# One decoder step on one core: halving the rotary products on GpSimd before VectorE sums them

## The chip, the core and the metric

The kernel runs on one core of a Trainium2 chip. A core has five engines that run their own instruction streams and meet at semaphores: TensorE (PE: matmuls, PEld: its weight loads), VectorE (DVE), ScalarE (ACT), GpSimd (POOL) and SyncE (SP, which here only starts DMAs). The metric is the device time of one execution in microseconds. Three runs of the kernel before took 2207.08, 2211.56 and 2211.88 us, median 2211.56. One execution was profiled: 2210.82 us, of which the span from the first to the last instruction is 2209.0 us. The rows below come from it.

## The reference, cut to what matters

The program is one layer of a decoder, in fp32, for a prompt of 1024 tokens and for eight decode tokens, each with a cache of 8192 positions. The part that the change touches is the attention of the decode tokens over their caches. A cached position t has a latent of 256 numbers (ckv) and one rotated key of 32 numbers (kpe), shared by the eight heads:

```
k_nope = ckv @ w_uk                      # 8 heads x 64
k      = rms_norm([k_nope, kpe])         # kpe the same for all heads
s[h,t] = q[h] . k[t,h] * scale           # then softmax over t, and p @ ckv
```

A score has therefore a part from the latent, a rotary part sum_d q_pe[h,d] * kpe[t,d] over d = 0..31, and a division by the key's norm. The change is in how the sum over those 32 products is formed.

## The kernel before, in words

After the input projections and the prompt's attention, `cache_and_merge` (from line 1401) goes through the eight decode tokens one after another. The work for one token is called a sequence here (b = 0 to 7). Its 8192 positions are 64 tiles of 128 (positions on partitions), taken two at a time: 32 pairs, n = 0 to 31. All engines have a loop over the same pairs, written out by hand in program order; semaphores that only count up tie them together. There is no planner.

For pair n TensorE transposes the two latent tiles (L1744), ScalarE keeps a rounded copy hi of them (L1919) and VectorE the rest lo (L2101), and TensorE multiplies hi and lo with the two parts of the weights, 12 matmuls of 128x512 (L1768). ScalarE squares the result (L2016) and copies the raw scores out of it (L2017); VectorE sums the squares per head (L2220). Only then may TensorE write that bank again: `keys` waits for `scored`, which L2017 counts.

The rotary part runs beside that. In `product` (line 1624) GpSimd multiplies the keys of two tiles with the token's rotated query, 2 tiles x 8 heads x 32 = 512 products per partition, into one of two buffers, `products[u % 2]`; it waits until VectorE has read the product before the last (`product_read`). In `rotary_scores` (line 2223) VectorE sums each 32 of them, two pairs later (PRODUCT_LAG = 2): in slot n of its loop it does lo of pair n, one sum of squares, other small work, then the rotary sum of pair n - 2, the other sum of squares, and in every fourth slot a sum for the rotary norm (L2230).

GpSimd has more to do in the same loop, in program order behind the product of its pair. It starts the gathers of the next sequence's chunks from the paged cache (`gather`, L1398, two indirect DMAs per chunk): chunks 0 and 1 at n = 20, then one each at n = 22, 23, 25, 27, 28 and 30 (GATHER_AT, line 1382). In sequence 0 it also gathers that sequence's own later chunks, ahead of the product at n = 4, 8, 12, 16 and 20. And it finishes the previous sequence: `tail_mean` at n = 1 (L1646, L1648), `tail_raw` at 2, `tail_norm` at 4, `tail_scale` and `tail_own` at 5, `tail_shift` at 13. ScalarE takes the result of `tail_mean` in `guess_norms` (L2028, L2030), which stands in its own loop at n = 3, between hi of pair 3 and the squares of pair 2. A `step` on GpSimd (class Steps, line 96) lets an instruction count a semaphore and makes GpSimd wait for it before it goes on.

At n = 18 TensorE weighs the latents of the previous sequence with its probabilities (`weigh`, L1780, 7.44 us), and VectorE refreshes the weights for the next one at n = 17 to 25 (L2076, L2084, L2090). In the last sequence VectorE and ScalarE split W_o for the next stage instead (L1949, L2135), from n = 19 on. After the sequences come the output projection, the gated MLP and the down projection, which the change does not touch.

Of the kernel before, what the change touches and what calls it, by code (L numbers as in the profile page):

```python
# [12 lines left out]
ALU = mybir.AluOpType  # L13
ACT = mybir.ActivationFunctionType
AX = mybir.AxisListType


P = 128
# [12 lines left out]
NH, DN, DR, DV = 8, 64, 32, 64  # L31
DH = DN + DR
HR = DR // 2
# [1367 lines left out]
def cache_and_merge(nc, io, keep):  # L1401

    START, PACE = 36, 7
    with ExitStack() as stack:
# [39 lines left out]
        raw, rot, ss = (cells[:, :, cut[n]:cut[n + 1]].rearrange("p a (t h) -> p a t h", h=NH) for n in range(3))  # L1444
# [7 lines left out]
        products = [c.at(f"product{n}", [P, 2 * NH, DR], F32, at) for n, at in enumerate((product_at, squares_at + 4 * 8 * DR))]  # L1452
        q_row = [c.at("q_row_even", [P, NH * DR], F32, small)[:], keep.q_row_odd[:]]
# [34 lines left out]
        product_made = keep.product_made = c.sem("product_made")  # L1488
        product_read = c.sem("product_read")
# [123 lines left out]
        def _(pool):  # L1613
# [8 lines left out]
            step = Steps(pool, pool_step)  # L1622

            def product(b, u):

                par, k, made = b % 2, 2 * (u % 4), b * PAIRS + u
                if u == 0:
                    pool.wait_ge(q_in[par], 16 * (b // 2 + 1))
                if u % 4 == 0:
                    pool.wait_ge(slot_in[par * CHUNKS + u // 4], 32 * (b // 2 + 1))  # L1630
                if made >= 2:
                    pool.wait_ge(product_read, made - 1)
                keys = kpe[:, (b * CHUNKS + u // 4) % RING, k * DR:(k + 2) * DR].rearrange("p (k d) -> p k d", d=DR)
                nc.gpsimd.tensor_tensor(products[u % 2][:].rearrange("p (k h) d -> p k h d", h=NH),  # L1634
                                        keys.unsqueeze(2).to_broadcast([P, 2, NH, DR]),
                                        q_row[par].rearrange("p (h d) -> p h d", d=DR).unsqueeze(1)
                                        .to_broadcast([P, 2, NH, DR]), ALU.mult).then_inc(product_made, 1)

            def tail_mean(b, a=0, z=TILES):

# [38 lines left out]
            def sequence(par, b, r):  # L1679
                for n in range(PAIRS):  # L1680
                    if b == 0 and n % 4 == 0 and 4 <= n < 4 * (CHUNKS - 2):
                        pool.wait_ge(summed, 2 * n)
                        gather(nc, io, keep, 0, (n // 4 + 2,))
                    product(b, n)
                    if b >= 1:
                        if n == MEAN_AT:
# [382 lines left out]
        def _(dve):  # L2069
# [25 lines left out]
            def sequence(par, b, r):  # L2095
                later = b > 0
                for n in range(PAIRS):
# [22 lines left out]
                    if n >= PRODUCT_LAG:  # L2120
                        rotary_scores(par, b, n - PRODUCT_LAG)
                    elif later:
                        rotary_scores(1 - par, b - 1, PAIRS - PRODUCT_LAG + n)
# [98 lines left out]

            def rotary_scores(par, b, u):
                dve.wait_ge(product_made, b * PAIRS + u + 1)
                nc.vector.tensor_reduce(rot[:, par, 2 * u:2 * u + 2, :].rearrange("p t h -> p (t h)"), products[u % 2][:],  # L2225
                                        AX.X, ALU.add).then_inc(product_read, 1)

            def rotary_sums(par, b, n):
                dve.wait_ge(kpe_squared, b * CHUNKS + n + 1)
# [28 lines left out]
            step = Steps(dve, dve_step)  # L2258
# [3 lines left out]
            for u in range(PAIRS - PRODUCT_LAG, PAIRS):  # L2262
                rotary_scores(1, NB - 1, u)
# [611 lines left out]
```

## Time and profile before

| | |
|---|---|
| runs | 2207.08, 2211.56, 2211.88 us, median 2211.56 |
| profiled execution | 2210.82 us, span 2209.0 us |
| mean granted TensorE clock | 0.993 |
| TensorE / VectorE / ScalarE / GpSimd busy | 98% / 69% / 44% / 32% of the span |

The cache attention lies between about 412 and 1304 us of the span. Times in rows are microseconds from the span's start, means of one instruction are nanoseconds. In a timeline row the bracket at the end says how long the engine was idle before and what released it; "x2" merges two instructions in a row into one row. TensorE's matmuls overlap, so two of them have starts 0.23 us apart although each lasts 0.39. Spans of GpSimd are rough; the distance between two starts is more to be trusted there.

### The profile page before, as it was taken

The page shows a single profiled execution, that of the slowest core. Times are in us where ns is not written, and L with a number is a line of the kernel's source. Part 1 is how long each engine was busy: PE and PEld are TensorE (multiplying, and loading weights), DVE is VectorE, ACT ScalarE, POOL GpSimd, SP SyncE. Part 2 cuts the span into 40 slices and gives each one's busy share as a digit, 9 for nine tenths or more (in the row PEclk, how much of TensorE's full clock was granted, in tenths as well). Part 3 has the DMA queues.
Part 4 walks back from the last instruction along what each step waited for, and adds up shares of the span by engine and source line. Part 5 has one row for each costly group of instructions (what it writes and reads, how often), then busy time and mean ns, then how long its engine had stood idle before and what let it go on. Part 6 is the DMA issues. An engine that isn't in the chain of part 4 may idle for free.

```text
span 2209.0 us, 33857 instructions
## 1 busy us (share of the span) xinstructions
PE 2155.2 (98%) x12537; PEld 1801.5 (82%) x12537; DVE 1530.3 (69%) x2353; ACT 972.2 (44%) x2273; POOL 702.2 (32%) x765
## 2 busy tenths in 40 slices
PE   8998899999999999999999989999999999999999
PEld 7987566788787878787878767799999999977776
DVE  4447676688787878787878785666767677654345
ACT  4445566556565656565656553312111111233333
POOL 1554211367474747474747352100000000000000
PEclk9999999999999999999999999999999999999999
DMA  5210100243131313131314032221111111044353
GB/s 163 66 29 1 61 16 20 84 141 124 66 115 59 121 53 128 48 132 46 134 43 149 25 129 96 78 75 44 47 47 47 47 47 44 23 174 148 132 188 125
DMA packets 95811, 183.20 MB, mean 83 GB/s; under 512 B 9416, under 2 KB 65568, under 8 KB 87311
## 3 DMA queue, kind: packets, MB, share of 16 engines
q1 hardware_dynamic: 79933, 96.53, 13.3%
q0 software_dynamic: 15744, 84.93, 11.3%
q8 instruction: 79, 1.29, 0.2%
q14 instruction: 55, 0.45, 0.1%
HBM read 167.39 MB, written 14.36 MB: 82 GB/s over the span
## 4 chain that ended last, share of the span: by engine, by line
PE 77%; DVE 3%; ACT 0%; issue 0%; DMA 0%; POOL 0%; SPq 0%; ACTq 0%; DVEq 0%; POOLq 0%
PE ca_banks L1768 31%; PE ca_banks L2376 22%; PE ca_banks L2649 11%; PE ca_banks L1744 5%; PE ca_banks L1828 4%; PE ca_banks L1780 3%; PE ca_banks L2625 0%; DVE ca_cells L2225 0%; DVE ca_cells L2220 0%; DVE ca_lo L2101 0%; PE ca_banks L1859 0%; DVE ca_room L2487 0%; DVE ca_down_lo L2689 0%; DMA ca_x<-in_x_prompt 0%; ACT ca_down_hi L2680 0%
## 5 line engine op out<-in xcount | busy, mean ns | idle before, releaser
L2016 ACT ACTIVATE ca_banks<-ca_banks 128x512 f32<-128x512 f32 x512 | 298.2, 582 | 324.1 <-PE ca_banks L1768 319.6
L1768 PE MATMUL ca_banks<-cache_w_hi,ca_hi 128*128 128x512 f32 x1024 | 427.6, 418 | 6.5 <-DVE ca_lo L2101 5.6
L2220 DVE TENSOR_REDUCE ca_cells<-ca_banks 128x8 f32<-128x512 f32 x512 | 352.3, 688 | 87.9 <-ACT ca_banks L2016 72.7
L1768 PE MATMUL ca_banks<-cache_w_lo,ca_hi 128*128 128x512 f32 x1024 | 403.0, 394 | 0.0
L1768 PE MATMUL ca_banks<-cache_w_hi,ca_lo 128*128 128x512 f32 x1024 | 401.3, 392 | 0.0
L1768 PEld LDWEIGHTS ca_banks<-cache_w_hi,ca_lo 128*128 128x128 f32 x1024 | 193.1, 189 | 46.5
L1768 PEld LDWEIGHTS ca_banks<-cache_w_hi,ca_hi 128*128 128x128 f32 x1024 | 192.9, 188 | 44.7 <-DVE ca_lo L2101 10.4
L1768 PEld LDWEIGHTS ca_banks<-cache_w_lo,ca_hi 128*128 128x128 f32 x1024 | 193.6, 189 | 32.3
L1634 POOL TENSOR_TENSOR ca_product<-cache_kpe,attn_q_row_odd 128x512 f32<-128x512 f32 x128 | 164.7, 1290 | 171.4 <-DVE ca_cells L2225 169.9
L2101 DVE TENSOR_TENSOR ca_lo<-ca_banks,ca_hi 128x512 fp32r<-128x512 f32 x256 | 175.0, 684 | 56.7 <-ACT ca_hi L1919 56.2
L1634 POOL TENSOR_TENSOR ca_product<-cache_kpe,ca_q_row_even 128x512 f32<-128x512 f32 x128 | 164.7, 1293 | 130.6 <-DVE ca_cells L2225 129.3
L1919 ACT ACTIVATE ca_hi<-ca_banks 128x512 fp32r<-128x512 f32 x256 | 154.5, 604 | 55.7 <-PE ca_banks L1744 55.7
L2225 DVE TENSOR_REDUCE ca_cells<-ca_product 128x16 f32<-128x512 f32 x256 | 172.9, 676 | 2.9 <-POOL ca_product L1634 2.9
L2572 POOL DMA_DIRECT2D out_new_conv_prompt<-ca_y x1 | 0.6, 612 | 542.3 <-ACT ca_y L2663 542.3
L2487 DVE RECIPROCAL ca_room<-ca_room 128x1032 f32<-128x1032 f32 x22 | 145.3, 6603 | 0.8
L2689 DVE TENSOR_TENSOR ca_down_lo<-ca_down_raw,ca_down_hi 128x1024 fp32r<-128x1024 f32 x44 | 53.9, 1225 | 97.0 <-ACT ca_down_hi L2680 97.0
L2421 ACT ACTIVATE ca_room<-ca_banks 128x1032 f32<-128x1032 f32 x22 | 22.8, 1036 | 219.9 <-PE ca_banks L2376 219.9
L2649 PE MATMUL ca_banks<-ca_down_hi,ca_g_hi 128*128 128x512 f32 x352 | 113.9, 405 | 2.2 <-DVE ca_gT L2490 1.9
L2376 PE MATMUL ca_banks<-mlp_h_hi,ca_gate_hi 128*128 128x344 f32 x528 | 113.4, 321 | 0.6 <-DVE mlp_h_lo L2185 0.6
L2376 PE MATMUL ca_banks<-mlp_h_lo,ca_gate_hi 128*128 128x344 f32 x528 | 113.3, 320 | 0.0
L2376 PE MATMUL ca_banks<-mlp_h_hi,ca_gate_lo 128*128 128x344 f32 x528 | 112.7, 319 | 0.0
L2376 PE MATMUL ca_banks<-mlp_h_hi,ca_up_hi 128*128 128x344 f32 x528 | 112.2, 321 | 0.0
(400 smaller groups left out, 4323.3 us busy)
## 6 DMA issues: line engine op xcount, KB each, us to landing
ca_down_raw<-in_w_down SPq DMA_DIRECT2D x44, 512.0 KB, 3.3
keep_w_uv<-in_w_gate SPq DMA_DIRECT2D x22, 512.0 KB, 3.8
ca_up_raw<-in_w_up SPq DMA_DIRECT2D x22, 512.0 KB, 3.6
keep_ctx<-in_w_down SPq DMA_DIRECT2D x22, 512.0 KB, 3.7
late_room<-in_x_prompt SPq DMA_DIRECT2D x8, 512.0 KB, 3.6
ca_m<-mixed_scratch SPq DMA_DIRECT2D x8, 512.0 KB, 5.3
ca_w_raw<-in_w_o SPq DMA_DIRECT2D x16, 256.0 KB, 2.5
ca_x<-in_x_prompt SPq DMA_DIRECT2D x8, 512.0 KB
```

The lines of the kernel that those rows point to most:

```text
L1634: nc.gpsimd.tensor_tensor(products[u % 2][:].rearrange("p (k h) d -> p k h d", h=NH), keys.unsqueeze(2).to_broadcast([P, 2, NH, DR]), q_ro ...
L1744: last = nc.tensor.transpose(TT[:, n % 2, (2 * t + ck) * P:(2 * t + ck + 1) * P], src, keep.ident[:])
L1768: last = nc.tensor.matmul(KK[:, t, :], x[:, n % 2, t, ck, :], w[:, par, ck, :], start=(m == 0), stop=(m == 5))
L1828: last = nc.tensor.matmul(OUT[0:n, a, g, :], h[:, k, 0:n], w[:, k, g * 512:(g + 1) * 512], start=(k == 4 * a and q == 0), stop=(k == 4 * a ...
L1919: nc.scalar.activation(hi[:, n % 2], TT[:, n % 2, :].rearrange("p (t c k) -> p t c k", t=2, c=2), ACT.Copy).then_inc(hi_done, 1)
L2016: nc.scalar.activation(SQ[:, t, :], KK[:, t, :], ACT.Square).then_inc(squared, 1)
L2101: nc.vector.tensor_tensor(lo[:, n % 2], TT[:, n % 2, :].rearrange("p (t c k) -> p t c k", t=2, c=2), hi[:, n % 2].bitcast(F32), ALU.subtra ...
L2220: nc.vector.tensor_reduce(ss[:, par, 2 * n + t, :], SQ[:, t, :].rearrange("p (h d) -> p h d", d=DN), AX.X, ALU.add).then_inc(summed, 1)
L2225: nc.vector.tensor_reduce(rot[:, par, 2 * u:2 * u + 2, :].rearrange("p t h -> p (t h)"), products[u % 2][:], AX.X, ALU.add).then_inc(produ ...
L2376: ins = nc.tensor.matmul(GU[kind][:, j, :], w[kind][:, k, :], h[:, k, j * F3:(j + 1) * F3], start=(k == 0 and n == 0), stop=(k == DC - 1 a ...
L2487: link(nc.vector.reciprocal(sig, sig))
L2649: last = nc.tensor.matmul(self.OUT[t][:, h, :], g[b][:, t * P:(t + 1) * P], w[b][:, h * 512:(h + 1) * 512], start=(f == 0 and k == 0), sto ...
```

## The change

GpSimd gets a second instruction per pair: once its products are written (it waits for them by a `step`), it adds the upper 16 of each 32 products to the lower 16, in place, and only then counts `product_made`. VectorE's sum then reads the lower 16 of each 32. The sums are of the same 32 products in another order.

```diff
-                nc.gpsimd.tensor_tensor(products[u % 2][:].rearrange("p (k h) d -> p k h d", h=NH),
-                                        keys.unsqueeze(2).to_broadcast([P, 2, NH, DR]),
-                                        q_row[par].rearrange("p (h d) -> p h d", d=DR).unsqueeze(1)
-                                        .to_broadcast([P, 2, NH, DR]), ALU.mult).then_inc(product_made, 1)
+                step(nc.gpsimd.tensor_tensor(products[u % 2][:].rearrange("p (k h) d -> p k h d", h=NH),
+                                             keys.unsqueeze(2).to_broadcast([P, 2, NH, DR]),
+                                             q_row[par].rearrange("p (h d) -> p h d", d=DR).unsqueeze(1)
+                                             .to_broadcast([P, 2, NH, DR]), ALU.mult))
+                halves = products[u % 2][:].rearrange("p t (a d) -> p t a d", a=2)
+                nc.gpsimd.tensor_tensor(halves[:, :, 0, :], halves[:, :, 0, :], halves[:, :, 1, :], ALU.add)\
+                  .then_inc(product_made, 1)
...
             def rotary_scores(par, b, u):
                 dve.wait_ge(product_made, b * PAIRS + u + 1)
-                nc.vector.tensor_reduce(rot[:, par, 2 * u:2 * u + 2, :].rearrange("p t h -> p (t h)"), products[u % 2][:],
-                                        AX.X, ALU.add).then_inc(product_read, 1)
+                nc.vector.tensor_reduce(rot[:, par, 2 * u:2 * u + 2, :].rearrange("p t h -> p (t h)"),
+                                        products[u % 2][:, :, 0:HR], AX.X, ALU.add).then_inc(product_read, 1)
```

## Rows read from the trace of the kernel before

**Rows 1.** The page, part 1: busy us, share of the span, instructions.

```profile
PE 2155.2 (98%) x12537; PEld 1801.5 (82%) x12537; DVE 1530.3 (69%) x2353; ACT 972.2 (44%) x2273; POOL 702.2 (32%) x765
```

**Rows 2.** Busy us (and instructions) per engine in stretches; clock, DMA.

```profile
core 0: us, PE busy (x) PEld busy (x) DVE busy (x) ACT busy (x) POOL busy (x), PEclk, DMA share, GB/s
918.20:1029.60 111.40, 111.26 (x649) 88.40 (x645) 92.27 (x148) 63.52 (x173) 67.69 (x59) 1.00 0.26 89
1253.06:1303.70 50.64, 47.19 (x220) 36.72 (x220) 44.00 (x71) 35.25 (x86) 25.51 (x22) 1.00 0.17 60
```

**Rows 3.** VectorE's groups: line, forms, count; busy us, mean ns; idle before.

```profile
L2225 DVE TENSOR_REDUCE ca_cells<-ca_product 128x16 f32<-128x512 f32 x256 | 172.9, 676 | 2.9 <-POOL ca_product L1634 2.9
...
L2230 DVE TENSOR_REDUCE ca_cells<-ca_kpe_sq 128x8 f32<-128x256 f32 x64 | 26.1, 408 | 0.0
```

**Rows 4.** Chain that ended last, last stretch: start us, us, what.

```profile
1258.43 0.68 DVE ca_cells L2225
...
1298.77 0.67 DVE ca_cells L2225
```

**Rows 5.** GpSimd's timeline behind the last sequence: start us, us, instruction, idle before.

```profile
1304.10 1.29 POOL L1618 TENSOR_TENSOR ca_msq<-ca_msq 128x512 f32<-128x512 f32 x1
1305.47 0.74 POOL L1619 TENSOR_TENSOR ca_msq<-ca_msq 128x256 f32<-128x256 f32 x1
1306.17 0.41 POOL L1646 TENSOR_TENSOR ca_cells<-ca_cells 128x128 f32<-128x128 f32 x1
```

**Rows 6.** GpSimd's groups, shapes apart.

```profile
L1619 POOL TENSOR_TENSOR ca_msq<-ca_msq 128x256 f32<-128x256 f32 x8 | 11.1, 1381 | 0.6
...
L1040 POOL TENSOR_TENSOR keep_ctx<-keep_ctx 128x128 f32<-128x128 f32 x9 | 4.1, 457 | 0.0
```

**Rows 7.** GpSimd's timeline, from product 20 to tail_mean (first row: sequence 0).

```profile
483.24 1.30 POOL L1634 TENSOR_TENSOR ca_product<-cache_kpe,ca_q_row_even 128x512 f32<-128x512 f32 x1
...
926.59 1.29 POOL L1634 TENSOR_TENSOR ca_product<-cache_kpe,ca_q_row_even 128x512 f32<-128x512 f32 x1 [2.57 <-DVE ca_cells L2225]
928.04 1.01 POOL L1398 DMA_INDIRECT cache_kpe<-in_cache_kpe,attn_index  x1 [0.15 <-issue]
...
932.82 2.52 POOL L1634 TENSOR_TENSOR ca_product<-cache_kpe,ca_q_row_even 128x512 f32<-128x512 f32 x2
935.51 0.98 POOL L1398 DMA_INDIRECT cache_kpe<-in_cache_kpe,attn_index  x1 [0.16 <-issue]
...
937.76 1.29 POOL L1634 TENSOR_TENSOR ca_product<-cache_kpe,ca_q_row_even 128x512 f32<-128x512 f32 x1
...
941.44 1.32 POOL L1634 TENSOR_TENSOR ca_product<-cache_kpe,ca_q_row_even 128x512 f32<-128x512 f32 x1
...
969.35 1.09 POOL L1646 TENSOR_TENSOR ca_cells<-ca_cells 128x512 f32<-128x512 f32 x1
970.53 0.62 POOL L1648 TENSOR_SCALAR ca_cells<-ca_cells 128x512 f32<-128x512 f32 x1
```

**Rows 8.** ScalarE's timeline where it asks for that mean (first row: sequence 1).

```profile
526.09 0.65 ACT L2028 ACTIVATE keep_w_uv<-ca_cells 128x512 f32<-128x512 f32 x1
...
971.77 0.65 ACT L2028 ACTIVATE keep_w_uv<-ca_cells 128x512 f32<-128x512 f32 x1
...
973.50 0.16 ACT L2017 ACTIVATE ca_cells<-ca_banks 128x8 f32<-128x8 f32 x1
```

**Rows 9.** TensorE's timeline there.

```profile
974.12 0.49 PE L1768 MATMUL ca_banks<-cache_w_hi,ca_hi 128*128 128x512 f32 x1
```

**Rows 10.** TensorE's timeline at a stop between two stages.

```profile
1942.01 1.12 PE L2649 MATMUL ca_banks<-ca_down_hi,ca_g_hi 128*128 128x512 f32 x2 [1.86 <-DVE ca_gT L2490]
```

**Rows 11.** The 2 us behind it, columns as in rows 2.

```profile
1942.00:1944.00 2.00, 1.99 (x5) 1.62 (x6) 1.83 (x3) 0.13 (x1) 0.00 (x0) 0.54 1.01 395
```

**Rows 12.** VectorE's timeline, the two-input instruction L2090.

```profile
931.87 0.72 DVE L2090 TENSOR_TENSOR cache_w_lo<-cache_fresh,cache_w_hi 128x512 fp32r<-128x512 f32 x1
...
941.25 2.07 DVE L2090 TENSOR_TENSOR cache_w_lo<-cache_fresh,cache_w_hi 128x512 fp32r<-128x512 f32 x1
```

## The prediction

> **What bounds the kernel now.** I read the page's busy shares first: TensorE (PE) is busy 98% of the span, GpSimd (POOL) 32% [rows 1]. Shares mean little over stages with different limits, so next the stretch of one sequence of the cache attention: in 111.40 us PE is busy 111.26, VectorE (DVE) 92.27, POOL 67.69 [rows 2]. PE sets the pace there; the edited engines are both covered. Of the shorter stretch from 1253.06 on, where the last sequence also splits W_o, PE is busy 47.19 of 50.64 us: there DVE sometimes comes last [rows 2]. So DVE's relief can be worth something in that stretch alone, and the question for the other seven sequences is whether POOL, with more to do, stays covered.
>
> **DVE's side.** The rotary sum over 512 elements takes 676 ns, one over 256 takes 408 [rows 3]: 0.27 us less per pair, 256 x 0.27 = 69 us of DVE time. In sequences 0 to 6 it lies beside PE and is worth nothing. In the chain of waits of the last stretch this sum stands seven times, the first and last of them shown [rows 4]: 7 x 0.27 = 1.9 us gained.
>
> **POOL's side, per pair.** An addition of two 256-element halves does not occur in the cache stage. The nearest row is L1619, the same in-place add of 128x256: 0.74 us where nothing disturbs it, issued 1.37 us after the 512-element operation whose result it waits for, the next instruction following 0.70 us later [rows 5]. That it reads runs of 16 should not matter: L1040 works on runs of 16 and takes 457 ns for 128 elements [rows 6], in line with 0.74 for 256 and 1.29 for 512. A product and what follows now costs 2.52 / 2 = 1.26, nearer 1.25 between two starts [rows 7]; then it costs 1.37 + 0.70 = 2.07. So each pair adds 0.82 us to POOL. Bounds: if the add took the 0.46 of L1040, 0.54 per pair; if it took the 1.29 of the product, 1.37.
>
> **Does POOL stay covered?** Over a whole sequence, yes: 67.7 + 32 x 0.82 = 93.9 of 111.4 us. But its other work comes in one burst: eight gathers at n = 20 to 30 and the previous sequence's tail from n = 1 on. There are only two product buffers, so POOL cannot work ahead by more than two pairs. I add the burst up in the sequence shown. POOL starts product 20 at 926.59, when DVE has read product 18 [rows 7]; with a shorter read 926.31. From there to the end of tail_mean it does 14 products (20 to 31, then 0 and 1): 14 x 1.25 = 17.5 us. The double gather takes 928.04 to 932.82 = 4.8, with 0.2 of issue before it; a single one (935.51 to 937.76, with 0.19 before it) 2.44, six of them 14.6; tail_mean from 969.35 to 970.53 + 0.62 = 1.8. Sum 38.9 [rows 7]. ScalarE (ACT) asks for the result at 971.77 [rows 8], 45.5 us after the start: today 5 to 6 us of these are idle POOL and nobody waits. With the change the sum is 38.9 + 14 x 0.82 = 50.4, the mean is ready at 976.7, and ACT stands 4.9 us.
>
> Behind ACT's guess are the squares and the copies of raw scores, and PE may not overwrite a bank of keys before its copy: today the copy ends at 973.50 + 0.16 and PE starts the next keys at 974.12 [rows 8, 9], so about 0.4 us of the delay is absorbed and PE loses 4.5. (Some of it falls earlier, where DVE waits for late products from n = 29 on; as POOL works through without a break, the total is the lateness at the last such place, not a sum of them. The rest of the tail keeps POOL late until about n = 6; PE has been shifted by then, and I charge nothing there.) Sequences 1 to 7 each have this burst before and at their start. The first one also has a gather of sequence 0 at n = 20, before product 20: POOL starts that product at 483.24 [rows 7] and ACT asks at 526.09 [rows 8], 42.9 us, so 50.4 - 42.9 - 0.4 = 7.1. Sum: 7.1 + 6 x 4.5 = 34 us.
>
> **The clock after a stop.** Once in the trace PE stands for 1.86 us, straight after full work, and goes on at 1942.01 with two matmuls taking 1.12 us [rows 10]; the granted clock over the next 2 us is 0.54, that is nearly all at 1.2 GHz instead of 2.4 [rows 11]. A stop of 3 to 5 us in each burst should do the same: if about 3 us of work then run at half speed, 1.5 us are lost, less where the low stretch falls into the stop itself. I take 1.4 a burst, 7 x 1.4 = 10 us; bounds 0 and 7 x 2 = 14.
>
> **Moved waits and queues.** The new wait stands on POOL between product and add; behind it are that pair's gather or tail step, and they are in the sums above. The gathers' DMAs start later, the first two by about half a microsecond, the last by about 6 us; that one brings chunk 7, which the next sequence reads 29 pairs further on. The SP queue's load of q rows waits for product_made of the sequence before: covered likewise. At the end POOL's last product comes about 1.3 us later, but SP's next load behind it waits for the W_o split on DVE anyway. All priced at nothing.
>
> **Sum.** 34 + 10 - 1.9 = 42 us on the profiled execution's 2210.82 us: 2253. The median of the three runs is 2211.56, so the same figure stands for it. A difference of 0.2% (4.4 us) is what a measurement can tell from none.
>
> **A rule of the skill.** DVE's L2090 takes 0.72 us at 931.87, while POOL issues gathers, but 2.07 at 941.25, beside a product that starts at 941.44 [rows 7, 12]; on POOL's side L1619 has a mean of 1381 ns against the 0.74 above [rows 5, 6]. So two-input instructions of the two engines do exclude each other. The Trainium skill says so in "SBUF — State Buffer", section "Who interferes with whom": a VectorE instruction with two SBUF inputs and a GpSimd instruction that reads SBUF lock each other out for a whole instruction; the trace agrees with its 2.07 us. It speaks against the change, since the add takes that lock as well.
>
> **Rivals.** (a) *The lock is what costs, POOL's lateness is covered.* The add holds DVE's two-input instructions 0.74 us more each time they meet: once per sequence (L2090 at n = 25, as in rows 12), 7 x 0.74 = 5.2, and seven times at the W_o split in the last stretch, 5.2. With the 1.9 back: 2210.8 + 10.4 - 1.9 = 2219. For it: rows 12. Against it: in the last stretch product and add together, 2.1 us, fit between a read and the next W_o split. (b) *Faster: the burst stays covered.* This needs at most (45.5 - 38.9 + 0.4) / 14 = 0.50 us more per pair (0.3 in the first burst). Then only DVE's relief is left, 2210.8 - 1.9 = 2209; if every one of the 13 later pairs of the last stretch profits, 13 x 0.27 = 3.5, and read 30 and 31 after it 0.5: 2207. Against it: the lower bound of 0.54 is already past that point, and gives 6 x 0.6 + 3.2 - 1.9 = 5 us: 2216. (c) *The add is as slow as the product.* 38.9 + 14 x 1.37 = 58.1, 12.6 late, 12.2 for PE: 6 x 12.2 + 14.8 + 10 - 1.9 = 96: 2307. For it: L1619's mean of 1381 beside busy DVE; against it: DVE's work in the burst is mostly reductions of one input. (d) *The change doesn't relieve DVE*, since 16 of 32 elements are read at a stride: costs 1.9 us more than the forecast, nothing else.
>
> **How the numbers follow.** Forecast (stops of 3 to 8 us per burst with or without the clock, 2230 to 2280): 0.65. (a) with mild stops and the lower bound, 2216 to 2230: 0.13. (c) and beyond 2280: 0.08. Covered: 0.14, of which about half within 4.4 us and half faster by more, since (b) at its best is -4. Faster 0.06, same 0.08, slower 0.86. Range for 8 in 10: 2218 to 2280.
>
> **What would show it.** Right: POOL busy about 94 us per sequence; an instruction of about 0.74 us behind each product; ACT's L2028 waiting 3 to 5 us for POOL seven times (nine in all exist); PE waiting at L1768 some 30 us in total, in seven places 111 us apart, with a lower granted clock behind them; periods of about 117 us instead of 111.4 for the sequences. Wrong: PE still busy 111 of 111.4 us (the burst is covered), an add well off 0.74 us (the size), or PE's waits spread over all pairs instead of seven places (the lock, or POOL saturated).

## The result and the profile after

The changed kernel took 2256.44 us (median of 4 runs, 2253.79 to 2260.92) against 2210.26 for the kernel before in the same series: ratio 1.0216, 95% interval 1.0198 to 1.0233, so slower and clear of noise. The forecast was 2253 us. The profiled execution is the slowest of the four: 2260.92 us, span 2259.2. Lines behind the edit stand 3 further down: L1768 is now L1771, L2028 L2031, L2101 L2104, L2225 L2228; the new add is L1639.

First the page, part 1, of the kernel after, as in [rows 1]:

```profile
PE 2170.7 (96%) x12537; PEld 1809.5 (80%) x12537; DVE 1455.7 (64%) x2353; ACT 972.3 (43%) x2273; POOL 895.0 (40%) x1021
```

VectorE lost 75 us of work and GpSimd gained 193. The groups of the two edited instructions, columns as in [rows 3]:

```profile
L1639 POOL TENSOR_TENSOR ca_product<-ca_product 128x256 f32<-128x256 f32 x256 | 192.2, 751 | 20.1
...
L2228 DVE TENSOR_REDUCE ca_cells<-ca_product 128x16 f32<-128x256 f32 x256 | 105.4, 412 | 91.5 <-POOL ca_product L1639 91.5
```

Add and sum cost what was forecast (0.74 us and 408 ns). But the sum now waits 91.5 us for the add, where it waited 2.9 for the product [rows 3]. Next the busy time over one sequence, from one weighing to the next, columns as in [rows 2]. The first row is another sequence of the kernel before; the others are of the kernel after: one sequence, and two short windows a little behind two stops of TensorE, to which the last section comes back.

```profile
core 0: us, PE busy (x) PEld busy (x) DVE busy (x) ACT busy (x) POOL busy (x), PEclk, DMA share, GB/s
688.42:799.87 111.45, 111.31 (x646) 88.45 (x646) 92.30 (x149) 63.55 (x173) 67.71 (x60) 1.00 0.26 89
...
939.96:1056.43 116.47, 112.04 (x647) 88.57 (x646) 81.81 (x150) 63.56 (x173) 91.38 (x92) 1.00 0.25 86
...
655.00:657.00 2.00, 2.00 (x7) 1.57 (x6) 1.85 (x5) 0.67 (x2) 1.84 (x3) 0.52 0.00 0
1010.00:1012.00 2.00, 2.00 (x12) 1.66 (x11) 1.64 (x4) 1.29 (x6) 1.90 (x2) 1.00 0.00 0
```

GpSimd is at 91.4 of 116.5 us, far from full, and yet the sequence takes 5 us longer: TensorE stands still for 4.4 of them (116.47 - 112.04). Where, the list of TensorE's waits says (line, what it waited for, us in all, times, longest):

```profile
PE ca_banks L1771 <- DVE ca_lo L2104: 20.4, 20, 1.9
PE ca_banks L1771 <- ACT ca_cells L2020: 17.5, 7, 2.5
```

37.9 us, where before there were 5.6 at the same line:

```profile
PE ca_banks L1768 <- DVE ca_lo L2101: 5.6, 8, 1.5
```

The starts with a wait in front of them, at the border of one sequence (TensorE's timeline):

```profile
977.48 0.50 PE L1771 MATMUL ca_banks<-cache_w_hi,ca_hi 128*128 128x512 f32 x1 [0.52 <-DVE ca_lo L2104]
...
995.48 0.50 PE L1771 MATMUL ca_banks<-cache_w_hi,ca_hi 128*128 128x512 f32 x1 [1.41 <-DVE ca_lo L2104]
...
1007.88 0.47 PE L1771 MATMUL ca_banks<-cache_w_hi,ca_hi 128*128 128x512 f32 x1 [2.51 <-ACT ca_cells L2020]
```

Every border has these three (0.5 or 1.05, then 1.4, then 2.5 us), the first one 1.88, 1.36 and 2.47. Behind them stands GpSimd in its burst. Its timeline from product 20 to the end of tail_mean, the answer to [rows 7]:

```profile
955.04 1.29 POOL L1634 TENSOR_TENSOR ca_product<-cache_kpe,ca_q_row_even 128x512 f32<-128x512 f32 x1 [1.75 <-DVE ca_cells L2228]
956.41 0.73 POOL L1639 TENSOR_TENSOR ca_product<-ca_product 128x256 f32<-128x256 f32 x1
...
962.08 1.29 POOL L1634 TENSOR_TENSOR ca_product<-cache_kpe,ca_q_row_even 128x512 f32<-128x512 f32 x1
963.45 0.73 POOL L1639 TENSOR_TENSOR ca_product<-ca_product 128x256 f32<-128x256 f32 x1
964.14 1.29 POOL L1634 TENSOR_TENSOR ca_product<-cache_kpe,ca_q_row_even 128x512 f32<-128x512 f32 x1
...
1004.05 1.08 POOL L1649 TENSOR_TENSOR ca_cells<-ca_cells 128x512 f32<-128x512 f32 x1
1005.21 0.62 POOL L1651 TENSOR_SCALAR ca_cells<-ca_cells 128x512 f32<-128x512 f32 x1
```

From 955.04 to 1005.83 are 50.8 us in which GpSimd waits for no other engine; the ledger said 50.4. A pair takes 2.06 us (962.08 to 964.14). Who was kept waiting: VectorE's rotary sum, with lo queued behind it (first and second stop), and ScalarE's guess, with the squares and copies behind it (third):

```profile
993.48 0.42 DVE L2228 TENSOR_REDUCE ca_cells<-ca_product 128x16 f32<-128x256 f32 x1 [2.32 <-POOL ca_product L1639]
...
994.74 0.68 DVE L2104 TENSOR_TENSOR ca_lo<-ca_banks,ca_hi 128x512 fp32r<-128x512 f32 x1
```

```profile
1005.87 0.63 ACT L2031 ACTIVATE keep_w_uv<-ca_cells 128x512 f32<-128x512 f32 x1 [2.95 <-POOL ca_cells L1651]
...
1007.58 0.16 ACT L2020 ACTIVATE ca_cells<-ca_banks 128x8 f32<-128x8 f32 x1
```

The three stops are one lateness: TensorE was set back 0.5 and 1.4 before ScalarE asked, so ScalarE stood 2.95 us and not 4.9, and the sum of the stops is 4.4.

The whole stage, from the first to the last `w_hi,ca_lo` keys matmul, grew from 889.6 us (413.7 to 1303.3) to 934.5 (413.7 to 1348.2): +44.9. The weighings cut it in three (their first rows, the kernel before and then the kernel after):

```profile
577.01 0.62 PE L1780 MATMUL ca_banks<-cache_lat_late,ca_probs 128*8 128x256 f32 x8
...
1245.55 0.83 PE L1780 MATMUL ca_banks<-cache_lat_late,ca_probs 128*8 128x256 f32 x11
```

```profile
585.08 0.83 PE L1783 MATMUL ca_banks<-cache_lat_late,ca_probs 128*8 128x256 f32 x12
...
1291.70 0.62 PE L1783 MATMUL ca_banks<-cache_lat_late,ca_probs 128*8 128x256 f32 x8
```

So +8.1 with the first border, +38.1 (6 x 6.35) over the other six, -1.25 in the last stretch; forecast were 8.5, 6 x 5.9 and -1.9. The span grew by another 5.3 us behind the stage. Part of it is a stop that the change makes there. GpSimd's last two pairs and its sums of squares come late, and TensorE waits for these; before it did not wait at this place:

```profile
1353.94 0.71 PE L1814 MATMUL ca_banks<-keep_ones,ca_msq 128*128 128x128 f32 x4 [1.53 <-POOL ca_msq L1619]
```

This stop, 1.3 to 1.7 us long, stands in every run below whose last pairs have the full add (e2, e3, e6, e7, e9 to e12) and in none of the others. Most of the rest is a lower clock: behind the stage the granted clock falls short of full by 6.8 us in all, before by 3.7. e1, which has no add, also has 6.8 there, so this part is not put down to the change.

### The profile page after: what moved, and what is told of

It is laid out like the page before. It is cut to its first block, busy times and chain, and to the rows that moved or that the text cites. A ratio compares the mean times of both kernels' runs of the same rounds, so it can differ in the third digit from the quotient of the medians.

```text
span 2259.2 us, 34113 instructions
## 1 busy us (share of the span) xinstructions
PE 2170.7 (96%) x12537; PEld 1809.5 (80%) x12537; DVE 1455.7 (64%) x2353; ACT 972.3 (43%) x2273; POOL 895.0 (40%) x1021
## 4 chain that ended last, share of the span: by engine, by line
PE 58%; POOL 17%; issue 3%; DVE 2%; ACT 1%; DMA 0%; POOLq 0%; SPq 0%; ACTq 0%; DVEq 0%
PE ca_banks L2379 22%; PE ca_banks L1771 15%; PE ca_banks L2652 11%; POOL ca_product L1634 7%; POOL ca_product L1639 4%; PE ca_banks L1831 4%; PE ca_banks L1783 3%; POOL cache_kpe L1398 2%; PE ca_banks L1747 2%; POOL cache_lat_far L1398 1%; POOL cache_lat_late L1398 1%; POOL cache_lat_near L1398 1%; PE ca_banks L2628 0%; POOL ca_cells L1649 0%; DVE ca_cells L2223 0%
## 5 line engine op out<-in xcount | busy, mean ns | idle before, releaser
L1771 PE MATMUL ca_banks<-cache_w_hi,ca_hi 128*128 128x512 f32 x1024 | 430.8, 421 | 38.0 <-DVE ca_lo L2104 20.4
L1771 PE MATMUL ca_banks<-cache_w_lo,ca_hi 128*128 128x512 f32 x1024 | 405.5, 396 | 0.0
L1771 PE MATMUL ca_banks<-cache_w_hi,ca_lo 128*128 128x512 f32 x1024 | 404.8, 395 | 0.0
L1771 PEld LDWEIGHTS ca_banks<-cache_w_hi,ca_hi 128*128 128x128 f32 x1024 | 194.3, 190 | 81.6 <-DVE ca_lo L2104 26.7
L1771 PEld LDWEIGHTS ca_banks<-cache_w_hi,ca_lo 128*128 128x128 f32 x1024 | 194.8, 190 | 46.9
L1771 PEld LDWEIGHTS ca_banks<-cache_w_lo,ca_hi 128*128 128x128 f32 x1024 | 195.4, 191 | 33.3
L2104 DVE TENSOR_TENSOR ca_lo<-ca_banks,ca_hi 128x512 fp32r<-128x512 f32 x256 | 174.9, 683 | 56.4 <-ACT ca_hi L1922 55.4
L1639 POOL TENSOR_TENSOR ca_product<-ca_product 128x256 f32<-128x256 f32 x256 | 192.2, 751 | 20.1
L2228 DVE TENSOR_REDUCE ca_cells<-ca_product 128x16 f32<-128x256 f32 x256 | 105.4, 412 | 91.5 <-POOL ca_product L1639 91.5
```

Source lines behind the costliest of these rows:

```text
L1639: nc.gpsimd.tensor_tensor(halves[:, :, 0, :], halves[:, :, 0, :], halves[:, :, 1, :], ALU.add)\
L1771: last = nc.tensor.matmul(KK[:, t, :], x[:, n % 2, t, ck, :], w[:, par, ck, :], start=(m == 0), stop=(m == 5))
L2104: nc.vector.tensor_tensor(lo[:, n % 2], TT[:, n % 2, :].rearrange("p (t c k) -> p t c k", t=2, c=2), hi[:, n % 2].bitcast(F32), ALU.subtra ...
```

## The experiments

Diffs are against the changed kernel; "before" is the kernel before, run beside it on the same chip.

**e1: VectorE reads 16, nothing is added** (the upper 16 products of each 32 are left out).

```diff
-                halves = ...
-                nc.gpsimd.tensor_tensor(halves[:, :, 0, :], ..., ALU.add).then_inc(product_made, 1)
+                # the product itself counts product_made
```

> VectorE reads 16 of each 32 products as after the change, GpSimd does no add (the upper 16 products are left out of the scores). Theory 'burst' (GpSimd is late at the end of the gathers and the tail, and holds ScalarE and TensorE there): no stops of TensorE around the sequences' borders, only VectorE's relief in the last stretch is left, -2 us: 2206 to 2210. Theory 'lock' (the add keeps VectorE's two-input instructions off): the same. If instead the read at a stride is what costs, it is slower than before by more than 5 us.

2209.8 us (before 2211.86), ratio 0.9983 [0.9967, 0.9998]. So the short read alone is a small gain, 0.4 to 7 us by the interval. The profiled stage is shorter by 5.3 us (413.6 to 1297.9), and not only in its last stretch (2.0): each sequence takes 111.1 us instead of 111.4. Its window of one sequence, columns as above, has TensorE without a gap:

```profile
686.90:797.97 111.07, 111.07 (x646) 88.43 (x646) 84.00 (x150) 63.49 (x173) 67.73 (x60) 1.00 0.27 90
```

**e2: the add alone; VectorE reads all 32** (so the upper half counts twice).

```diff
-                                        products[u % 2][:, :, 0:HR], AX.X, ALU.add)
+                                        products[u % 2][:], AX.X, ALU.add)
```

> GpSimd adds as after the change, VectorE still reads all 32 (the upper 16 products count twice in the scores). Theory 'burst': seven times the stops of the changed kernel, 4.4 to 4.9 us each, plus the lower clock behind them, and no relief in the last stretch: 2254 to 2264. Theory 'lock': near the changed kernel too. A theory that the stride of VectorE's read matters: clearly below 2250.

2254.45 us, 1.0183 [1.0166, 1.02]. The loss is the add's, all of it; and the long read doesn't make it worse.

**e3 and e4: the change only outside the burst, or only in it** (`BURST`: pairs 20 to 31 before a border and 0 to 6 behind it, 133 of 256).

```diff
+    BURST = u >= 20 and b < NB - 1 or u <= 6 and b > 0
+    # e3: add and short read where not BURST; e4: where BURST
```

> The change at 123 of 256 pairs: everywhere but in the pairs 20 to 31 of sequences 0 to 6 and 0 to 6 of sequences 1 to 7. Theory 'burst': GpSimd is never late, no stops: 2206 to 2211. Rival 'rate' (each add costs its share wherever it stands, 46 us / 256 = 0.18 us): 123 x 0.18 = 22 us more, 2232. Theory 'lock': the refresh instructions at n = 17 and 18 and the W_o split still meet the add: 2212 to 2220.

> The change only at the other 133 pairs, 20 to 31 and 0 to 6 around the seven borders. Theory 'burst': all of the loss, without the last stretch's relief: 2252 to 2262. Rival 'rate': 133 x 0.18 = 24 us, 2234. Theory 'lock': only the two-input instructions at n = 20 to 25 meet the add, at most 5 us: 2216.

e3: 2205.77 us, 0.9968 [0.9948, 0.9987]; e4: 2258.35 us, 1.0206 [1.0188, 1.0223]. Inside the stage half of the adds cost everything and the other half nothing: e3's stage is 3.2 us shorter than before (415.5 to 1301.9). Behind the stage e3 keeps the 1.5 us stop for the sums of squares. TensorE's waits in e3, and then in e4:

```profile
PE ca_banks L1773 <- DVE ca_lo L2106: 4.4, 7, 1.0
```

```profile
PE ca_banks L1773 <- DVE ca_lo L2106: 21.2, 20, 2.9
PE ca_banks L1773 <- ACT ca_cells L2022: 17.8, 7, 2.6
```

e3 is the version that beats both kernels, the one before by 0.13 to 0.52%.

**e5 and e8: a shorter add** (8, and then 2, of the 16; the rest of the upper products is left out).

```diff
-                halves = products[u % 2][:].rearrange("p t (a d) -> p t a d", a=2)
+                halves = products[u % 2][:].rearrange("p t (a d) -> p t a d", a=2)[:, :, :, 0:8]   # e8: 0:2
```

> The change with an add of 8 of each 16 instead of 16 (a quarter of the products is left out of the scores): 128 elements per partition. By the 457 ns of a 128-element add a pair costs GpSimd 0.54 us more instead of 0.82. Theory 'burst' has a point from which it decides, 0.50 us per pair: the lateness behind the point is 14 x 0.04 = 0.6 us per border, 3 in the first, so 2208 to 2220. Rival 'rate' (the loss grows in proportion): 46 x 0.54 / 0.82 = 30 us, 2240.

> The change with an add of only 2 of each 16 (most of the upper products are left out): the wait between product and add stays, the add has 32 elements and takes about 0.28 us, 0.3 to 0.4 us per pair. Theory 'burst': below the point of 0.50, no stops except perhaps one at the first border: 2205 to 2211. Rival 'the wait between the two instructions is what costs': near the changed kernel, above 2240.

e5: 2219.61 us, 1.0031 [1.002, 1.0043]; e8: 2206.46 us, 0.9972 [0.996, 0.9984]. So the instruction and its wait cost nothing by themselves; their length in the burst does, from a point on. e5's adds take 463 ns, and on its GpSimd timeline a pair costs 1.79 us before a product and 2.13 before a gather:

```profile
965.10 1.31 POOL L1634 TENSOR_TENSOR ca_product<-cache_kpe,ca_q_row_even 128x512 f32<-128x512 f32 x1
966.50 0.46 POOL L1641 TENSOR_TENSOR ca_product<-ca_product 128x128 f32<-128x128 f32 x1
967.23 0.98 POOL L1398 DMA_INDIRECT cache_kpe<-in_cache_kpe,attn_index  x1 [0.27 <-issue]
...
969.48 1.30 POOL L1634 TENSOR_TENSOR ca_product<-cache_kpe,ca_q_row_even 128x512 f32<-128x512 f32 x1
970.85 0.46 POOL L1641 TENSOR_TENSOR ca_product<-ca_product 128x128 f32<-128x128 f32 x1
971.27 1.30 POOL L1634 TENSOR_TENSOR ca_product<-cache_kpe,ca_q_row_even 128x512 f32<-128x512 f32 x1
```

Before it was 1.25 and 1.45 (926.59 to 928.04, [rows 7]): 7 pairs with 0.54 and 7 with 0.68 more are 8.5 us, 1.5 above the 7.0 that were free (45.5 - 38.9 + 0.4). At each later border TensorE stood 1.43 to 1.49 us, at ScalarE's copy alone; the expectation had 0.6, because it had no higher price in front of a gather. In e8 the same sum (1.57 to 1.60 and 2.09 us per pair) is 6.7 to 6.9, just below 7.0, and the sequences take 111.0 to 111.1 us, as in e1, without a stop; only the first border keeps some (1.2, 0.3 and 1.0 us). The point of decision lies where the ledger has it.

**e7: the change only at pairs 17 to 31 of the last sequence.**

```diff
+    # add and short read only where b == NB - 1 and u >= 17
```

> The change only at pairs 17 to 31 of the last sequence, where there are no gathers and VectorE comes last; all else as before. Theory 'burst' with VectorE's relief in the last stretch: 2 to 5 us faster than before, 2205 to 2208. Rival 'the relief is eaten by the add taking the lock from the W_o split': no faster than before, 2210 to 2214.

2210.53 us, 0.9989 [0.998, 0.9999]: a gain of about 2.4 us by the ratio, near the 1.9 of the chain [rows 4], but with the time at the lower end of the rival's range and an interval that reaches to almost nothing. The profiled stage is 1.3 us shorter than before (413.75 to 1302.12), and behind it stands the stop for the sums of squares, 1.5 us. So the relief is there, and what eats part of it is a late result of GpSimd; that the lock on the W_o split has a part in it is not shown.

**e6: the rest of the tail later**, to give GpSimd time before ScalarE asks.

```diff
-MEAN_AT, RAW_AT, NORM_AT, OWN_AT, SHIFT_AT = 1, 2, 4, 5, 13
+MEAN_AT, RAW_AT, NORM_AT, OWN_AT, SHIFT_AT = 1, 2, 6, 7, 13
-                    if n == 3 and later:
+                    if n == 5 and later:
                         guess_norms(b - 1)
```

> The change as it is, but ScalarE takes the mean for its guess at pair 5 instead of 3, and GpSimd does tail_norm at 6 instead of 4, tail_scale and tail_own at 7 instead of 5. Theory 'burst' with its ledger: ScalarE then asks at 978.2 for a mean that is ready at 976.7 and no longer waits; what is left is the lateness of the products themselves for VectorE, largest near pairs 31 to 4, some 2 us per border past the slack: the waits of TensorE on the score copy (17.5 us) go, about 14 us of stops stay, 2218 to 2234. Rival 'the sum of GpSimd's work at the border is lost wherever it is waited for': 2250 to 2260.

2251.62 us, 1.0176 [1.016, 1.0191]: my expectation missed, and the time lies in the rival's range. ScalarE no longer waits, but the third stop came back 22 us later (34.4 behind the second instead of 12.4), with 1.9 to 2.0 us instead of 2.5. VectorE's timeline, then TensorE's:

```profile
1137.85 1.12 DVE L2243 TENSOR_REDUCE ca_top<-ca_cells 128x8 f32<-128x520 f32 x1 [2.95 <-POOL ca_cells L1673]
...
1139.80 0.68 DVE L2106 TENSOR_TENSOR ca_lo<-ca_banks,ca_hi 128x512 fp32r<-128x512 f32 x1
```

```profile
1140.54 0.50 PE L1773 MATMUL ca_banks<-cache_w_hi,ca_hi 128*128 128x512 f32 x1 [1.94 <-DVE ca_lo L2106]
```

VectorE's maximum over the scores at n = 9 (TOP_AT) waits for `tail_own`, which I had moved later with the guess, and lo is queued behind it. The first two stops stayed. If the rival were right, the next place would take the loss again; the next run tries that.

**e11: the same with the maximum and what follows it one slot later too.**

```diff
+# as e6, and:
-TOP_AT, PEAK_AT, SPREAD_AT, TOTAL_AT, CTX_AT = 9, 11, 13, 17, 21
+TOP_AT, PEAK_AT, SPREAD_AT, TOTAL_AT, CTX_AT = 10, 12, 14, 17, 21
+# SHIFT_AT = 14; TensorE's turn_top at 12, spread_top at 14
```

> The late tail (ScalarE's guess at n = 5, the norm at 6, scale and own at 7) with VectorE's maximum over the scores, the two steps behind it and the shift each one slot later (10, 12, 14, 14). With the late tail alone the third stop of each border was 1.9 to 2.0 us at VectorE's lo, behind a maximum that waited 2.95 us for GpSimd's tail; one slot is 3.6 us, so it should go, and the two stops by late products (0.5 to 1.05 and 1.37 us) should stay: seven times 1.95 us less than 2251.6, and up to 3 us of clock: 2234 to 2239 us. Rival (GpSimd's work in the border is lost at whatever waits next): 2247 to 2254 us.

2231.78 us, 1.0086 [1.0063, 1.0109], 2 us below the range and far below the rival's. The third stop is gone at every border, the first two stand; TensorE's waits:

```profile
PE ca_banks L1771 <- DVE ca_lo L2104: 20.3, 20, 1.9
```

**e9 and e10: a third buffer.** Products go through one buffer, the add writes its 256 sums into one of three (e9) or two (e10, the control).

```diff
-                if made >= 2:
-                    pool.wait_ge(product_read, made - 1)
+                depth = 3 if b < NB - 1 else 2          # e10: 2
+                if made >= depth:
+                    pool.wait_ge(product_read, made - depth + 1)
+                if made >= 1:
+                    pool.wait_ge(product_made, made)
...
+                nc.gpsimd.tensor_tensor(sums16[...][:], both[:, :, 0, :], both[:, :, 1, :], ALU.add)
```

> The add writes its 256 sums to one of three small buffers (128x256) and all products go through one 128x512 buffer; GpSimd may so be three pairs ahead of VectorE's reads instead of two (in the last sequence two). GpSimd also waits for its own last add before the next product: an estimate of 0.05 to 0.15 us per pair, 0.7 to 2 us per border, from the product-to-add distance of 1.37 us with such a wait. Theory (what counts is GpSimd's work between product 20 and the end of the tail against the time that TensorE gives for it, wherever the lateness shows): one slot more of lead is some 3.6 us more time per border, against stops of 4.9 us; less the new wait, 2 to 3.4 us per border stay: 2221 to 2236 us. Rival (each wait for an add costs by itself, lead or no lead): 2250 to 2270 us, as with two buffers.

> The control for the three buffers: the same arrangement (one product buffer, the add writes small buffers, GpSimd waits for its last add) with two of them, so the lead is that of the changed kernel. Theory: as the changed kernel, plus 0.7 to 2 us per border for the new wait: 2256 to 2272 us. Rival (in-place adds with rows of 16 apart were what made the add or VectorE's read slow): 2215 to 2245 us.

e10: 2262.34 us, 1.0231 [1.0209, 1.0252], as expected. e9: 2250.84 us, 1.0179 [1.0158, 1.0199]: 11.5 us less than its control, but far above the 2221 to 2236 expected and at the lower end of the rival's range. The rival itself (each wait costs, lead or no lead) does not hold, since only the lead differs between the two. e9's GpSimd timeline, then e10's, at the start of a burst:

```profile
832.86 1.31 POOL L1639 TENSOR_TENSOR ca_product<-cache_kpe,attn_q_row_odd 128x512 f32<-128x512 f32 x1 [7.22 <-DVE ca_cells L2233]
834.25 0.74 POOL L1644 TENSOR_TENSOR ca_sums<-ca_product 128x256 f32<-128x256 f32 x1
835.14 1.01 POOL L1398 DMA_INDIRECT cache_kpe<-in_cache_kpe,attn_index  x1
```

```profile
831.03 1.30 POOL L1639 TENSOR_TENSOR ca_product<-cache_kpe,attn_q_row_odd 128x512 f32<-128x512 f32 x1 [7.17 <-DVE ca_cells L2233]
832.41 0.74 POOL L1644 TENSOR_TENSOR ca_sums<-ca_product 128x256 f32<-128x256 f32 x1
834.91 1.30 POOL L1639 TENSOR_TENSOR ca_product<-cache_kpe,attn_q_row_odd 128x512 f32<-128x512 f32 x1 [1.75 <-DVE ca_cells L2233]
```

I had priced one slot of lead at a slot's usual 3.6 us. But VectorE's reads are late behind the weighing and then follow one another quickly; the control stands only 1.75 us between product 19 and 20, and that is what the third buffer removes. The two stops by late products went (0.56 and 1.37 at six of seven borders); the third stayed at 2.97 instead of 3.13: 2.1 us less per border. In e9 the clock also fell at more borders: what its granted share is short of full adds up to 13.7 us over the stage (without its first microseconds), against 10.2 in the control.

**e12: both remedies**, e9's buffers with e11's tail; the add at all 256 pairs.

> The add at all 256 pairs, with both remedies together: three small buffers (with them alone the two stops by late products went at six of seven borders, and 2.97 us at ScalarE's guess stayed) and the late tail with the late maximum (with it alone the stop at the guess went, and the two stops by late products stayed). Theory (the whole loss is GpSimd's lateness at these places, and nothing else of the change costs time): only the first border keeps stops, 2.5 and 1.4 us as with three buffers alone, and up to 0.5 us per border at the maximum; against the time with the late tail and maximum, 2231.8, the stops fall from 20.3 to about 6 to 9 us: 2211 to 2221 us. Rival (two remedies move the same lateness to a further place, or the adds cost time of their own): 2228 to 2236 us.

2224.19 us, 1.0055 [1.0034, 1.0075], 3 us above the range. All three stops are gone at six borders (0.3 to 0.6 us are left), the first border keeps 2.44, 1.07 and 1.40; behind 424 us the stage has the full clock throughout. TensorE's waits:

```profile
PE ca_banks L1776 <- DVE ca_lo L2109: 10.9, 16, 2.4
```

So three quarters of the loss go with the lateness. The stage is still 12.4 us longer than before (416.2 to 1318.2): 7.2 up to the first weighing, 6.2 in six sequences of 112.45 us, -0.95 behind them. Of the one microsecond a sequence the list of waits shows 0.3. The rest is small delays that end before TensorE's matmuls in flight do, so that no idle time shows. When nothing is late, a pair's first keys matmul starts 0.35 us behind its four transposes, which last 0.60. In the sequence from 699.16 four pairs have 0.59 to 0.91 there. One of them, with VectorE's wait ahead of it:

```profile
770.15 0.42 DVE L2233 TENSOR_REDUCE ca_cells<-ca_sums 128x16 f32<-128x256 f32 x1 [1.31 <-POOL ca_sums L1644]
...
771.23 0.60 PE L1752 MATMUL ca_banks<-keep_ident,cache_lat_far 128*128 128x128 f32 x4
771.82 0.50 PE L1776 MATMUL ca_banks<-cache_w_hi,ca_hi 128*128 128x512 f32 x1
```

Together the four are 1.4 us late; the first of them, 33 us behind the weighing, was late by 0.4 in the kernel before as well. Ahead of two of them VectorE had waited for GpSimd's add, 1.3 us here and 2.3 at the next. What holds the last one is not shown.

## Why the prediction was right, point by point

- **The kind of cost.** The question was rightly put, "whether POOL, with more to do, stays covered", and it is decided in the burst alone: e3 against e4 shows it. With the change in its half of the pairs outside the burst nothing is lost inside the stage; in the other half, everything.
- **GpSimd's price per pair.** 0.82 us was forecast from the one add of this size [rows 5]; measured 0.81 (2.06 - 1.25). That runs of 16 don't matter held: 751 ns mean.
- **The ledger.** 50.4 us forecast, 50.8 measured. TensorE's stops at one of the six later borders, 4.5 forecast, were 4.35 to 4.96; a border whose clock did not fall and whose first stop was short cost 5.0 in all (116.4 against 111.4). The cost was said to be "the lateness at the last such place"; it was, but it came in three places a border and not in one: two where VectorE waits for a product (1.9 to 2.4 us), and the last with 2.5. So ScalarE waited 2.9 us each time, a little below the "3 to 5" among the signs. e9 and e11 each take away one kind and leave the other. Sum of the waits: 37.9 - 5.6 = 32.3, against 34.
- **The first border.** The 8.1 us against 8.5 are closer than their parts. The stops there are 5.7 us, not 7.1, and 1.27 of them stood there before. But the clock fell behind the first of them, and that delay lies inside the ledger, ahead of ScalarE's question. By the ledger itself the forecast is near: the mean was to come 7.5 us behind the 526.09 of [rows 8] and came 6.9 behind it. A second fall of the clock, behind the third stop, adds the rest.

```profile
532.98 0.63 ACT L2031 ACTIVATE keep_w_uv<-ca_cells 128x512 f32<-128x512 f32 x1 [2.92 <-POOL ca_cells L1651]
```

- **"The rest of the tail ... I charge nothing there."** Right for this kernel; with the guess moved to n = 5 (e6) exactly that part became the next wait. The ledger has an end at each reader of the tail, and moving one end is only worth the distance to the next.
- **The clock.** After five stops, at four of the seven borders, the granted clock falls to the lower of its two levels (1.2 GHz) for a while (0.52 in the window from 655). What it is short of full adds up to 8.5 us over the stage, where 10 were forecast. Seven falls of 1.4 were forecast; that five of 1.7 come near it is luck in part.
- **VectorE's relief.** The step "in sequences 0 to 6 it lies beside PE and is worth nothing" was a little off: in e1 each sequence is 0.35 us shorter and the last stretch 2.0. The place shows in the trace of before: some 33 us behind each weighing, after the 2.07 us of L2090, a pair's first keys matmul starts 0.7 us behind its transposes, and in e1 0.36 there as everywhere. In the changed kernel the last stretch gives back 1.25 of the 1.9.

```profile
721.60 0.60 PE L1744 MATMUL ca_banks<-keep_ident,cache_lat_late 128*128 128x128 f32 x4
722.34 0.50 PE L1768 MATMUL ca_banks<-cache_w_hi,ca_hi 128*128 128x512 f32 x1
```

- **What the sum lacked.** A stop costs more than its idle time: TensorE's busy time between two weighings also grew, from 111.31 to 112.04 us, with the clock at full in both. Ahead of each stop stand a pair's four transposes, which last 0.60 us; without a stop the next matmul starts 0.35 behind their start, while they still run. So the first 0.25 us of each delay show as busy time, three times a border.
- **The end of the last sequence.** "At the end POOL's last product comes about 1.3 us later ... priced at nothing" was wrong: behind that product stand GpSimd's sums of squares, and TensorE waits 1.53 us for them.

**The rivals.** (a), the lock: VectorE's L2090 (now L2093) has a maximum of 1.38 us instead of 2.08, and an add that starts while it runs takes 1.23 us:

```profile
969.97 0.68 DVE L2093 TENSOR_TENSOR cache_w_lo<-cache_fresh,cache_w_hi 128x512 fp32r<-128x512 f32 x1
...
970.02 1.23 POOL L1639 TENSOR_TENSOR ca_product<-ca_product 128x256 f32<-128x256 f32 x1
```

All adds together are 192.2 - 256 x 0.736 (their median) = 3.8 us longer for it, on GpSimd and over the whole stage: the lock is there and small; e4, 2216 us by the lock, took 2258. (The Trainium skill, "SBUF — State Buffer", section "Who interferes with whom", has it that the order of issue decides who is blocked. By the starts in the trace it agrees here: L2093 started at 969.97, the add at 970.02, and it is the add that is long. It does not agree in [rows 7, 12]: there L2090 started 0.19 us ahead of the product and took 2.07 us itself.) (b), the burst stays covered, needs at most 0.50 us more per pair, and the change has 0.81; e8, with less than that, and e3 show the covered case. (c), an add as slow as the product, and (d), no relief from reading at a stride, fall with 751 and 412 ns.

## What to carry to other kernels

An engine that is busy 32% or 40% of the time can still set the pace in one part of each period: add up its work between the last place where it waits for others and each place where others wait for it, and compare with the time between these places. Up to the free time in that ledger work costs nothing, beyond it each microsecond is TensorE's; so put new work on such an engine outside its burst (e3) rather than everywhere. Do it for the end of the last period as well, where other results wait behind the same queue. When a late result is given more time, follow every other reader of it as well, and price a buffer by the idle time that it removes, not by the slot that it spans.

## What was not expected of the hardware

The clock did not fall after every stop of the same length. After 2.52 us of standing up to 653.85 the window from 655 above shows a granted clock of 0.52; after 2.51 us up to 1007.88 the window from 1010 shows 1.00, with matmuls of the same kind on both sides. Behind its first microseconds, where it is low in most runs, the clock fell five times in the stage of the changed kernel, in e2 three times, and in e12, whose longest stop is 2.44 us, never. In the changed kernel a border with a fall takes 118.8 us, the one with the same three stops and no fall 117.3; in e10 it is 119.0 to 119.1 against 117.5. So a fall costs some 1.5 us there. What decides stays open.

An add in front of a gather costs GpSimd almost the same however short it is: with 0.74, 0.46 and 0.26 us of add the gather's first DMA starts 2.25, 2.13 and 2.09 us after the product, and 1.45 without one. In front of another product it is 2.06, 1.79 and 1.57 against 1.25.
